# The third pass of an eight-core two-layer trunk in another order, with the first half of each block's transposes in the banks of the spatial products

## The diff under test

- **Transposes.** `turn_x1` becomes `turn_first`, 16 transposes into D (both halves), placed ahead of `gate_c` 3, and `turn_second`, 16 into one group's tile, after it. A block takes 21 groups in place of 22.
- **h2.** As the first transposes now end before `gate_c` 3 has read h2, the first fill on each of the two engines waits for `s_gg`, the last gate of the block.
- **Order on TensorE.** The spatial products go in pairs between the u groups of the next block (in the last block, after the gates from the second on). The first `out_two` group goes through its chunks in order and waits for each mixed chunk by itself.
- **DVE, ACT, POOL.** The mixes go in pairs: two evictions, then two products. Both even fills stand ahead of `gate_sg` 3, the first odd fill ahead of `gate_tanh` 3. The work on the third row of the next block's x1 moves up: its square ahead of an x1 square, its root ahead of two other roots, its `x1_rows` ahead of `v_norm` 3.
- **Outside the block.** The first loads for pass 3 go from round `NR - 6` to round `NR - 14`; `mix_b(NB - 1)` from round `first_end + 1` to `first_end + 4`.

```diff
-        fill_order = [(bank_o, t) for t in range(8)] + [(bank_t, i) for i in range(2)] + [(bank_u, i) for i in range(4)]
+        fill_order = [(bank_o, t) for t in range(8)] + [(bank_t, 0)] + [(bank_u, i) for i in range(4)]
...
-                fill_order += [(bank_t, 2 * b + 2 + i) for i in range(2)]
+                fill_order.append((bank_t, b + 1))
...
-                if n == NR - 6:
+                if n == NR - 14:
...
+            def turn_two(b, f0, dst):
+                for half in range(2):
+                    f = f0 + half
+                    for cc in range(2):
+                        for t in range(4):
+                            o0 = half * 1024 + cc * 512 + t * 128
+                            ins = pe.transpose(dst[:, o0:o0 + 128],
+                                               TB3[:, t, (2 * f + cc) * 128:(2 * f + cc + 1) * 128], ident[:])
+                    ins.then_inc(s_t3, 1)
+
+            def turn_first(b):
+                take("D0")
+                take("D1")
+                pe.wait_ge(s_tb3, 4 * b + 4)
+                turn_two(b, 0, DbT)
+                freed["D0"] = (s_h3v, 2 * b + 1)
+                freed["D1"] = (s_h3a, 2 * b + 1)
+
+            def turn_second(b):
+                g = group()
+                assert g == bank_t[b]
+                turn_two(b, 2, GRPT[g])
+                freed[GN[g]] = (s_h3v, 2 * b + 2)
+                freed[GN[g] + "a"] = (s_h3a, 2 * b + 2)
...
+            def out_two_first(b):
+                g = group()
+                for k in range(8):
+                    pe.wait_ge(s_mt, 8 * b + k + 1)
+                    for nb in range(2):
+                        ins = pe.matmul(GRP[g][:, nb * 512:(nb + 1) * 512], us[:, k, 0:128],
+                                        Wc[:, k, nb * 512:(nb + 1) * 512], start=(k == 0), stop=(k == 7))
+                ins.then_inc(s_w2, 1)
+                freed[GN[g]] = (s_w2f, 4 * b + 1)
...
-                gate_c(b, 0)
-                gate_c(b, 1)
-                spatial(b, 0)
-                gate_c(b, 2)
-                spatial(b, 1)
+                for i in range(3):
+                    gate_c(b, i)
+                    if not more and i >= 1:
+                        spatial(b, 2 * i - 2)
+                        spatial(b, 2 * i - 1)
+                if more:
+                    turn_first(b + 1)
                 gate_c(b, 3)
...
                 if more:
+                    turn_second(b + 1)
                     u_first(b + 1)
...
+                    for i in range(1, 4):
+                        spatial(b, 2 * i - 2)
+                        spatial(b, 2 * i - 1)
+                        u_next(b + 1, i)
+                    spatial(b, 6)
+                    spatial(b, 7)
+                else:
+                    for j in range(4, 8):
+                        spatial(b, j)
+                out_two_first(b)
+                for t in range(1, 4):
                     out_two(b, t)
...
             def odd_fill2(b, f):
...
+                if b >= 1 and f == 1:
+                    act.wait_ge(s_gg, 4 * b)
+                src = DbT if f < 2 else GRPT[bank_t[b]]
...
                 if rows:
+                    out_square(m + 2)
                     x1_square(m + 1)
-                    out_square(m + 2)
                     out_square(m + 3)
...
-                for i in range(1, 4):
+                for i in range(1, 3):
                     gate_tanh(b, i)
                 if more:
                     odd_fill2(b + 1, 1)
+                gate_tanh(b, 3)
+                if more:
                     odd_fill2(b + 1, 3)
...
-                if r == first_end + 1:
+                if r == first_end + 4:
                     mix_b(NB - 1)
...
             def even_fill2(b, f):
...
+                if b >= 1 and f == 0:
+                    v.wait_ge(s_gg, 4 * b)
...
+            def mix_pair(b, j):
+                mix_in(b, j)
+                mix_in(b, j + 1)
+                mix_out(b, j)
+                mix_out(b, j + 1)
...
                     x1_norm(b + 1, 0)
+                    x1_rows(b + 1, 2)
                 v_norm(b, 3)
                 if rows:
+                    x1_rows(b + 1, 3)
                     x1_norm(b + 1, 1)
-                    x1_rows(b + 1, 2)
-                    x1_rows(b + 1, 3)
                     x1_norm(b + 1, 2)
...
                 gate_u(b, 1)
-                mix_c(b, 0)
+                if not more:
+                    mix_pair(b, 0)
                 gate_sg(b, 2)
                 gate_u(b, 2)
-                mix_c(b, 1)
                 if more:
                     even_fill2(b + 1, 0)
+                    even_fill2(b + 1, 2)
+                else:
+                    mix_pair(b, 2)
                 gate_sg(b, 3)
-                if more:
-                    even_fill2(b + 1, 2)
                 gate_u(b, 3)
-                for j in range(2, 8):
-                    mix_c(b, j)
+                for j in range(0 if more else 4, 8, 2):
+                    mix_pair(b, j)
...
                 if rows:
                     root_one(0, m + 1, s_wq3, s_wr)
-                    root_one(1, m + 1, s_x1q, s_x1r)
+                    root_one(0, m + 2, s_wq3, s_wr)
                 v_root(b, 3)
                 if rows:
-                    root_one(0, m + 2, s_wq3, s_wr)
+                    root_one(1, m + 1, s_x1q, s_x1r)
                     root_one(0, m + 3, s_wq3, s_wr)
```

More of the change, by code:

```diff
@@ L1035, in out_two @@
                 n = 4 * b + t
-                if t == 0:
-                    pe.wait_ge(s_mt, 8 * b + 8)
                 for nb in range(2):
@@ L1053, in tensor_program @@
                 out_one(1, t)
-            turn_x1(0)
+            turn_first(0)
+            turn_second(0)
             pe.wait_ge(s_wi, 128)
@@ L1067, in tensor_program @@
                     out_one(b + 1, 3)
-                gate_c(b, 0)
-                gate_c(b, 1)
-                spatial(b, 0)
-                gate_c(b, 2)
-                spatial(b, 1)
+                for i in range(3):
[5 more added lines that the diff above has]
+                    turn_first(b + 1)
                 gate_c(b, 3)
-                spatial(b, 2)
                 if more:
-                    turn_x1(b + 1)
-                spatial(b, 3)
-                if more:
+                    turn_second(b + 1)
                     u_first(b + 1)
[L1080 to L1085, removed]
-                spatial(b, 6)
-                spatial(b, 7)
-                if more:
-                    u_next(b + 1, 3)
-                for t in range(4):
+                    for i in range(1, 4):
[9 more added lines that the diff above has]
+                for t in range(1, 4):
                     out_two(b, t)
@@ L1241, in odd_fill2 @@
                 act.wait_ge(s_t3, 4 * b + f + 1)
-                src = GRPT[bank_t[2 * b + f // 2]]
+                if b >= 1 and f == 1:
+                    act.wait_ge(s_gg, 4 * b)
+                src = DbT if f < 2 else GRPT[bank_t[b]]
                 for cc in range(2):
@@ L1695, in gate_u, with mix_in @@
                                 in1=uT[:, 2 * i:2 * i + 2, :], op=ALU.mult).then_inc(s_us, 1)
-            def mix_c(b, j):
+            def mix_in(b, j):
                 n = 8 * b + j
@@ L1705, in mix_c, with mix_out @@
                                        op0=ALU.mult, op1=ALU.add).then_inc(s_sve, 1)
+            def mix_out(b, j):
+                n = 8 * b + j
                 v.wait_ge(s_sve, n + 1)
```

## The program it belongs to

```python
for l in range(DEPTH):                                   # DEPTH = 2
    shift, scale, gate = split(silu(cond) @ w_ada[l] + b_ada[l])
    h = rmsnorm(x, norm_pre[l]) * (1 + scale) + shift
    out = mixer_ap(h, ...) if l % 2 == 0 else mixer_c(h, ...)
    x = x + gate * rmsnorm(out, norm_post[l])

def mixer_c(h, p):                                       # layer 1
    u, v, gate = split(h @ w_in, 3)                      # 1024 -> 3 x 1024
    u = gelu(u)
    v = layernorm(gelu(v), ln_g, ln_b)
    sv = einsum('gpq,bnqgc->bnpgc', w_s, chunks(v)) + b_s   # chunks of 128 positions
    return (u * sv * silu(gate)) @ w_out
```

## The kernel as it stood

| | |
|---|---|
| plain runs, median of 3 | 2026.07 us (1964.19 to 2113.96) |
| the profiled execution | 1943.21 us |
| its span on the slowest core | 1941.6 us (cores: 1935.4 to 1941.6) |
| busy share of the span: PE, ACT, DVE, POOL | 93%, 53%, 48%, 19% |
| pass 1, pass 2, pass 3, about | 0 to 395, 395 to 1127, 1127 to 1942 us |

### Profiler output for the unedited kernel

How to read it: one execution, slowest core, us unless ns; L and a number is a source line. 1 busy time by engine, 2 the same in 40 slices (tenths; PEclk the granted TensorE clock), 3 DMA queues, 4 the chain that set the end, 5 groups by cost and what they waited for, 6 DMA issues and landing times.

```text
span 1941.6 us, 36061 instructions; the slowest of 8 cores (1935.4 to 1941.6 us)
## 1 busy us (share of the span) xinstructions
PE 1814.8 (93%) x12721; PEld 922.4 (48%) x12721; DVE 929.9 (48%) x1388; ACT 1021.8 (53%) x1350; POOL 361.0 (19%) x570
## 2 busy tenths in 40 slices
PE   1899999979999999999999989999999999999996
PEld 0544545435555555555555544444444444444442
DVE  7256666532333333211111145566675676766756
ACT  1465556467777777777777743333343333333421
POOL 1134545350000000000000021213122131231210
PEclk9999999999999999999999999999999999999997
DMA  9845443227654344110100050203112032030211
GB/s 254 205 143 140 143 144 120 86 65 185 143 112 104 75 107 116 55 36 13 39 10 7 10 157 1 87 23 109 54 56 87 22 109 87 23 104 18 75 44 44
DMA packets 62001, 165.60 MB, mean 85 GB/s; under 512 B 8706, under 2 KB 26114, under 8 KB 61570
## 3 DMA queue, kind: packets, MB, share of 16 engines
q1 hardware_dynamic: 56546, 149.41, 25.2%
q0 software_dynamic: 5280, 13.90, 5.0%
q10 hardware_dynamic: 2, 0.01, 0.0%
HBM read 131.82 MB, written 45.36 MB: 91 GB/s over the span
## 4 chain that ended last, share of the span: by engine, by line
PE 72%; DVE 9%; issue 6%; POOL 6%; DMA 3%; ACT 2%; DVEq 0%; SPq 0%; POOLq 0%; ACTq 0%
PE ps_D L902 13%; PE ps_B L732 5%; PE ps_A L732 5%; PE ps_C L836 4%; PE ps_A L836 4%; PE ps_B L836 4%; POOL sb_rt L1798 3%; PE ps_D L722 3%; PE ps_A L1040 3%; PE ps_C L846 3%; PE ps_A L846 2%; PE ps_B L846 2%; PE ps_B L1040 2%; PE ps_C L1040 2%; DVE sb_sg L1685 2%
## 5 line engine op out<-in xcount | busy, mean ns | idle before, releaser
L902 PE MATMUL ps_D<-sb_KR,sb_P 128*128 128x129 bf16 x4416 | 302.8, 220 | 0.3 <-ACT sb_P L1096 0.3
L902 PEld LDWEIGHTS ps_D<-sb_KR,sb_P 128*128 128x128 bf16 x4416 | 260.9, 97 | 79.8 <-issue 74.5
L1096 ACT ACTIVATE sb_P<-ps_C 128x1024 bf16<-128x1024 f32 x187 | 190.9, 1021 | 65.4 <-PE ps_C L846 61.2
L1096 ACT ACTIVATE sb_P<-ps_A 128x1024 bf16<-128x1024 f32 x185 | 188.9, 1021 | 66.8 <-PE ps_A L846 65.7
L1096 ACT ACTIVATE sb_P<-ps_B 128x1024 bf16<-128x1024 f32 x180 | 183.7, 1021 | 57.9 <-PE ps_B L846 55.8
L1796 POOL TENSOR_SCALAR sb_rt<-sb_ms 128x1 f32<-128x1 f32 x120 | 48.7, 406 | 886.3 <-ACT sb_sq L1097 765.2
L836 PE MATMUL ps_C<-sb_QA,sb_KT 128*128 128x512 bf16 x374 | 111.5, 380 | 8.5 <-DVE sb_onT L1538 7.4
L836 PE MATMUL ps_A<-sb_QA,sb_KT 128*128 128x512 bf16 x370 | 109.9, 378 | 4.0 <-ACT sb_P L1096 1.8
L1798 POOL TENSOR_TENSOR sb_rt<-sb_rt,sb_mhalf 128x1 f32<-128x1 f32 x160 | 108.5, 678 | 23.7
L732 PE MATMUL ps_A<-sb_hT,sb_W_in 128*128 128x512 bf16 x480 | 108.5, 379 | 0.5 <-ACT sb_W_in L1096 0.5
L836 PE MATMUL ps_B<-sb_QA,sb_KT 128*128 128x512 bf16 x360 | 106.9, 378 | 2.0 <-DVE sb_R L1595 1.1
(11 more groups left out here) (240 smaller groups left out, 3018.2 us busy)
## 6 DMA issues: line engine op xcount, KB each, us to landing
sb_X<-xs SPq DMA_DIRECT2D x32, 512.0 KB, 9.3
sb_adar<-w_adaT SPq DMA_DIRECT2D x32, 512.0 KB, 6.4
sb_Y<-xs SPq DMA_DIRECT2D x32, 512.0 KB, 5.2
ys<-sb_Y SPq DMA_DIRECT2D x32, 512.0 KB, 3.1
sb_adas<-w_adaT SPq DMA_DIRECT2D x16, 512.0 KB, 12.0
sb_Wi<-w_inc POOLq DMA_DIRECT2D x8, 768.0 KB, 9.7
sg_d<-sb_sgA SPq DMA_DIRECT2D x10, 512.0 KB, 5.1
qa_d<-sb_qab SPq DMA_DIRECT2D x10, 512.0 KB, 3.1
```

What stands on the lines that cost most here:

```text
L902: ins = pe.matmul(DbO[:, c // 2, c % 2, 0:129], pb[:, half * 512 + c * 128:half * 512 + (c + 1) * 128], KR[:, 2 * d["pair"] + half, 0:129] ...
L1096: return act.activation(out=out, in_=in_, func=func, scale=scale, bias=bias)
```

## Measured

The edit saved 3.9% of the run time.

The changed kernel took 1885.97 us in the median (1884.93 to 1887.96, four runs), beside 1995.13 (1961.08 to 2113.96) for the kernel before on the same chip: a ratio of 0.9611, interval 0.9587 to 0.9634. Its profiled execution took 1887.96 us, 55.3 less than the 1943.21 of before (0.9716); I had forecast 1885, 58.7 less. The ratio compares with runs of before at 1961.08 and 1964.19 us, some 20 us above that execution, so about 3% of it is the change's. The slowest core is now core 7.

A forecast was written before the change was run, and what follows sets the result against it. The prediction took TensorE's queue to set the time, with only its gaps to be won; 47 (blocks) + 5.7 (last block) + 2.2 (entry) + 0.8 (prologue) + 3 (start of pass 2) = 58.7 off 1943.2 gave 1885 us, range 1868 to 1946.

The forecast's parts named there:

- Blocks: Pass 3, nine blocks: `u_first` no longer waits for the last gate's bank; 73.4 us a block, gain 47 us, bounds 22 and 53.
- the cover: First `out_two` group, pass 3: matmuls on chunks already mixed hide the last mixes; costed at nothing, up to 1 us without.
- `x1_norm` 3: TB3's fourth row, pass 3: ends near 9.8 us after gate 0; `turn_first` wants it at 10.4, slack 0.5.
- rival 2: Pass 3: the fourth row stays late, `turn_first` waits 1.8 us in eight blocks, 14 us: 1899; chance 0.13.
- The root's power: GpSimd root instruction, pass 3: 0.57 us median, 1.33 at most; the worst costs 0.2 us a block.
- Rival 1: Pass 3: the 0.6 us gap before `u_first` also drops the clock, 15 to 26 us: 1900 to 1911; chance 0.13.
- Rival 3: Pass 3: the stall only moves; fills come as late as the bank did, blocks gain nothing: 1932; chance 0.08.
- rival 4: Pass 3: a late TB3 row holds gate 3, fills and `u` groups; slower past 7.3 us late; chance 0.04.
- Last block: End of pass 3: spatial products and mixes go two gates earlier, mixing ends sooner; gain 5.7 us, bounds 4 and 7.5.
- Prologue: Pass 3 prologue: `u_first(0)` takes an earlier bank, its second half still needs an even fill; gain 0.8 us, 0 to 1.3.
- Entry: Entry to pass 3: earlier loads remove the first `out_one`'s wait for MX; gain 2.2 us, 1.5 to 2.3.
- start of pass 2: Pass 2: later `mix_b` lets the first `turned_copy` go at once; gain 3 us, capped at 3.8 by a prompt-query load.

The follow-up runs named there:

- e2: Changed kernel with first transposes still in D but behind the last gate group, and tanh 3 ahead of the odd fills: 1881.33 us.
- e4: Changed kernel with both sets of transposes in group tiles behind the last gate group, so neither new tile nor new place: 1906.79 us (profiled).
- e9: Changed kernel with the first `out_two` group waiting once for all eight mixed chunks: pass 3 797.9 us on cores 0 to 3 (+38.2).
- e8: Changed kernel with the work on the fourth x1 chunk (square, root, `x1_rows`) back in its old order: 1895.78 us.
- e5: Changed kernel with two unused multiplications on VectorE before each block's first even fill, lengthening the wait at `u_first`: 1894.53 us.
- e6: Changed kernel with four unused multiplications on VectorE before each block's first even fill, lengthening the wait at `u_first`: 1919.11 us.
- e7: Changed kernel with the second even fill moved back behind `gate_sg` 3: 1900.71 us.

## Looking back

### Why the prediction was right, and where it was not

*Two readings of rows.* TensorE's row has five slices below 9, not four: I overlooked the second, an 8, in pass 1, which the change does not touch. And three waits of 2.6 us stand on two of the three banks; on the third one of the three is block 0's 1.49. No term of the sum rests on either.

*Blocks, 47 us.* Gate 0 of block 0 to that of the last block is 646.2 us (1193.88 to 1840.05), forecast 646.8; a block 73.30, forecast 73.4; `u_first` 16.16 after gate 0, forecast 16.2, its wait 0.36 in the row, which with the tail of 0.16 that no longer overlaps is 0.52 of the 0.6 that I had. In e2, where no row shows a wait, the block is 72.80, against the bare sum of 72.7. The 0.5 between e2 and the changed kernel is that 0.52: an idle stretch costs its length in the row and the overlap that it breaks.

What my reasons missed there is where the gain comes from. I argued from the bank of the last gate. e4 keeps that stall and still has 74.92 a block: 3.9 of the 5.5 us are gone without the new tile and place, with the smaller waits ahead of `u_first` and, in most blocks, the slow clock behind it.

*"I cost that at nothing; without the cover it is up to 1 us."* The cover held, but this bound was mis-sized: without it the wait is 2.7 us a block, and the clock and the broken overlap take about 1 us more in the mean (e9). I had counted only the mixes that outlast the spatial products, not that the group stands still from its start.

*`x1_norm` 3, slack 0.5.* It ended at 10.25, not 9.8, and the slack was 0.15. The root was early (ended at 1422.47 in that block); the instruction stood behind `gate_sg` 0 and `gate_u` 0 on VectorE, until 1423.33. I had followed the chain through ScalarE and GpSimd, not this queue. The reordering was needed: e8 puts 1.06 us a block where rival 2 had 1.8.

*The root's power.* From 1231 us on, its instruction takes 567 ns in the median and 1091 at most, and the row of the first transposes' waits above shows 0.2 us once in all pass 3, not in every block. The Trainium skill, "SBUF — State Buffer", section "Who interferes with whom", has VectorE with two SBUF inputs and GpSimd's reads contend for a shared port pair. I took from it that the root would often be the long one; the trace does not agree, as the median is the short one.

*Rival 1, the clock.* It falls: no group after the 0.36 was slow, and e5 shows none after 1.63. The Trainium skill, "TensorE: Matmul & The Clock Gate", section "A second HAM failure mode: psum-queue depth-cycling", has frequent short idle spells between groups that cycle through PSUM banks swing the clock. The changed block cycles through three banks with one such spell in 73.30 us, and its granted clock is 1.00. In the blocks of the changed order the drop came only behind waits of 2.1 us and more, and behind part of those (e4, e6, e9).

*Rival 3*, 1932, falls with the result itself; *rival 4* needed 7.3 us of lateness, and the trace has none.

*Last block, 5.7.* From its gate 0 to the end of the first `out_two` group: 33.0 before (1888.91 to 1921.89), 26.2 after, gain 6.7, within the bounds (6.4 in the mean of the eight cores). `out_two_first` starts before the last two mixes, with a wait of 3.47 shortly ahead of it, and takes 5.02 at the slow pace on core 7 where I had 5.8; five of the other cores have 5.6 to 5.9. TensorE's rows, and VectorE's last two:

```profile
1840.05 3.62 PE L994 MATMUL ps_B<-sb_h,sb_Wi 128*128 128x512 bf16 x16
...
1860.40 0.38 PE L1036 MATMUL ps_D<-sb_W_sT,sb_vh 128*128 128x128 bf16 x4 [3.47 <-DVE sb_svt L1724]
...
1861.44 5.02 PE L1046 MATMUL ps_C<-sb_Wc,sb_us 128*128 128x512 bf16 x16
1866.29 3.62 PE L1056 MATMUL ps_A<-sb_Wc,sb_us 128*128 128x512 bf16 x16
```

```profile
1862.03 1.40 DVE L1724 SCALAR_TENSOR_TENSOR sb_svt<-ps_D,sb_lngc,sb_R 128x512 f32<-128x512 f32 x2
1863.35 1.28 DVE L1733 TENSOR_TENSOR sb_us<-sb_svt,sb_us 128x512 bf16<-128x512 f32 x2
```

*Prologue, 0.8, bounds 0 to 1.3.* The way from the first `out_one` to the group behind `u_first(0)` went from 43.09 us on core 3 to 41.27 on core 7, 1.8. But it differs by more than that between cores (42.3 to 43.5 before, 41.3 to 43.8 after); the mean went from 42.7 to 42.2, 0.6, within the bounds. `u_first(0)` still waits, now 3.24 us for a fill (the waits above).

*Entry, 2.2, and start of pass 2, 3 (capped at 3.8).* In the mean pass 2 gained 5.1 us where the two terms make 5.2, but that is luck, as both missed. The MX wait of the earlier trace rows is gone on all cores, but only five of eight had it before (0.6 to 2.2 us, 0.9 in the mean): the entry was sized by the worst core. The start of pass 2 so gave about 4.2 in the mean, above its cap. On the core that sets the time it gave nothing: core 7 has 732.0 us in pass 2, and had 731.1 before. The cap was taken from one landing on core 3, 6.4 us after the issue. The same load, the last of the first four, took 4.2 to 8.4 us on the eight cores before, 5.6 on core 0 after, and 9.7 on core 7 after. There TensorE waited 3.97 us until 448.62, and from there to 470 its granted clock was 0.86, where it was 1.00 on core 7 before: the slowness behind the wait that my term named without giving it a price. The load, then that stretch by windows, after and before (core 7):

```profile
sb_QP<-qp_d SPq DMA_DIRECT2D x1, 128.0 KB, 9.7
```

```profile
448.62:470.00 21.38, 21.38 (x178) 11.02 (x179) 8.09 (x15) 13.03 (x14) 0.67 (x1) 0.86 0.82 208
448.62:470.00 21.38, 21.38 (x210) 11.73 (x208) 8.65 (x16) 15.80 (x17) 0.67 (x1) 1.00 0.89 215
```

The mechanism was as told, but a cap set by a transfer whose time differs by some us between cores is no single number where the slowest core counts.

*The sum.* In the mean of the eight cores the blocks gained 47.2, the last block 6.4 and the prologue 0.6, against 47, 5.7 and 0.8, and the span 60.0 against 58.7. The slowest core gained 55.3, 3.4 less than forecast, because the last core now stands further above the mean (7.4 us; 2.7 before), late in pass 1 (396.5 against a mean of 392.8), which the change does not touch, and in pass 2. That the forecast comes within 3 us of the measured time therefore owes something to chance.

### What to carry to other kernels

When one engine sets the time, walk its new order with the start of each producer, and for each producer read all that stands before it in its own queue; that walk gave the block to 0.1 us here, and the one producer whose queue I skipped was 0.45 us late. Try a moved step in its new buffer at its old place too: the buffer was enough here, and the move cost about 5 us. Price a cover by taking it away: the chunk-by-chunk waits, which I called free, held 38 us. Read a wait on a transfer on every core before you take its end from one.

### What the runs showed of the hardware

The same lone wait of 3.22 us was followed by a group at a granted clock of 0.68 in one block and of 1.00 in the next, in one run and on one core (e6). Over eight cores, groups that ran in part at the lower level were 42 of 72 after 3.22 us, 11 of 72 after 2.12 us and a little more (e4), and none after 1.63 and 1.76 (e5, e7). A slow group cost about 1.7 us (77.76 against 76.06 for the block, e6). The same 128 KB load of the prompt queries landed 4.2 to 8.4 us after its issue on the eight cores of the kernel before, and 9.7 us after it on core 7 of the changed one.
